# RWKV scan inverse kept as compact 32x32 blocks

## The diff under test

The inverse and its helpers are kept as [128, 4, 32] instead of [128, 4, 64]: for each head only the two diagonal 32x32 blocks, one per 32 partitions. Levels 2 to 16 are done by `blocks`, four 32x32 products on the diagonal tiles of the array for each head pair, in place of two 64x64 ones. Level 32 is done by `crossed`, two 32x32 products per pair, from a kept copy of the off-diagonal block (`across`), so that it needs no mask. GpSimd masks only four levels, on half the columns, and has a new operation, `spread`, which places the two blocks in a full 64x64 matrix (`whole`) that the last subtraction completes and `solve` uses. VectorE reads the scores with two copies and an add in place of one copy. Elementwise work on the inverse (masks, copies out of PSUM, subtractions, transposes) covers half the elements.

```diff
+def blocks(pe, out, lhsT, rhs):
+    for g in range(P // H):
+        r = slice(H * g, H * g + H)
+        ins = pe.matmul(out[r], lhsT[r], rhs[r], start=True, stop=True)
+    return ins
+
+def crossed(pe, out, lhsT, rhs, half):
+    for side in range(2):
+        r, o = C * side + H * half, C * side + H * (1 - half)
+        ins = pe.matmul(out[o:o + H], lhsT[r:r + H], rhs[r:r + H], start=True, stop=True)
+    return ins
...
     def lower(n, lv):
...
             for hp in range(HP):
-                ins = quad(pe, m.place(d, 0, 0, hp), m.lt(d, n_lv * n + lv)[:, hp, :], m.inv(d)[:, hp, :])
+                if lv < n_lv - 1:
+                    ins = blocks(pe, m.u_place(d, hp), m.lt(d, lv)[:, hp, :], m.inv(d)[:, hp, :])
+                else:
+                    ins = crossed(pe, m.u_place(d, hp), m.across(d, n)[:, hp, :], m.inv(d)[:, hp, :], d)
...
             for hp in range(HP):
-                ins = quad(pe, packed(m.new_place(d, hp), b), m.u(d)[:, hp, :],
-                           picked(m.inv_t(d, n)[:, hp, :], b, 1 - d))
+                if lv < n_lv - 1:
+                    ins = blocks(pe, packed(m.new_place(d, hp), b), m.u(d)[:, hp, :],
+                                 picked(m.inv_t(d, n)[:, hp, :], b, 1 - d))
+                else:
+                    ins = crossed(pe, m.far_place(d)[:, hp, :], m.u(d)[:, hp, :], m.inv_t(d, n)[:, hp, :], 1 - d)
...
+    def spread(n):
+        for d in range(2):
+            pool.wait_ge(sem["inv_kept"], 2 * ((n_lv - 1) * n + n_lv - 2) + d + 1)
+            pool.tensor_tensor(m.whole(d).rearrange("p h (a n) -> p h a n", a=2),
+                               m.inv_t(d, n)[:, :, None, :].broadcast_to([P, HP, 2, H]),
+                               m.const("half")[:, None, :, None].broadcast_to([P, HP, 2, H]), ALU.mult) \
+                .then_inc(sem["spread"], s.one("spread"))
...
     def read_scores(n, d):
         dve.wait_ge(sem["scored"], s.next("scored"))
...
-        dve.tensor_copy(m.at(d), scored(d, 3, "K")).then_inc(sem["at_out"], s.one("at_out"))
-        dve.scalar_tensor_tensor(m.inv_t(d, n), scored(d, 3, "K"), -1.0, mask("up1" if d == 0 else "lo1"), ALU.mult, ALU.mult) \
+        near, far = scored(d, 3, "K")[:, :, H * d:H * d + H], scored(d, 3, "K")[:, :, H * (1 - d):H * (1 - d) + H]
+        own, other = m.const("half")[:, d:d + 1], m.const("half")[:, 1 - d:2 - d]
+        dve.tensor_copy(m.across(d, n), far)
+        dve.tensor_scalar(m.at(d), near, own, None, ALU.mult).then_inc(sem["dve_step"], s.one("dve_step"))
+        dve.tensor_tensor(m.mats_br(d, n), scored(d, 3, "R"), mask("upto" if d == 0 else "from"), ALU.mult)
+        dve.wait_ge(sem["dve_step"], s.made("dve_step"))
+        dve.scalar_tensor_tensor(m.at(d), m.across(d, n), other, m.at(d), ALU.mult, ALU.add) \
+            .then_inc(sem["at_out"], s.one("at_out"))
...
+        dve.wait_ge(sem["at_out"], s.made("at_out"))
+        dve.scalar_tensor_tensor(m.inv_t(d, n), m.at(d), -1.0, mask("up1" if d == 0 else "lo1", H), ALU.mult, ALU.mult) \
             .then_inc(sem["dve_step"], s.one("dve_step"))
```

More of the change, by code:

```diff
@@ L26 @@
 C = 64
+H = C // 2
 HP = 4
@@ L105 @@
           ("cos", 256), ("sin", 256), ("reset", 512),
-          ("before", 64), ("after", 64), ("upto", 64), ("from", 64), ("lo1", 64), ("up1", 64)] + \
-         [(f"lo{b}", 64) for b in LEVELS] + [(f"up{b}", 64) for b in LEVELS] + \
-         [("ident64", 64), ("head_sum", 32), ("head_rows", 128)]
+          ("before", 64), ("after", 64), ("upto", 64), ("from", 64), ("lo1", 32), ("up1", 32)] + \
+         [(f"lo{b}", 32) for b in LEVELS[:-1]] + [(f"up{b}", 32) for b in LEVELS[:-1]] + \
+         [("ident64", 64), ("half", 2), ("head_sum", 32), ("head_rows", 128)]
 CCOL = {}
@@ L117 @@
 PHASE_COLS = 3200
+SPARE = PHASE + 2272
 SEMAPHORES = [
@@ L1533, in lower, with join @@
         for d in range(2):
-            pe.wait_ge(sem["lt_out"], s.next("lt_out"))
+            if lv < n_lv - 1:
+                pe.wait_ge(sem["lt_out"], s.next("lt_out"))
             pe.wait_ge(sem["joined" if lv else "masked"], s.next("joined" if lv else "masked"))
             for hp in range(HP):
-                ins = quad(pe, m.place(d, 0, 0, hp), m.lt(d, n_lv * n + lv)[:, hp, :], m.inv(d)[:, hp, :])
+                if lv < n_lv - 1:
+                    ins = blocks(pe, m.u_place(d, hp), m.lt(d, lv)[:, hp, :], m.inv(d)[:, hp, :])
+                else:
+                    ins = crossed(pe, m.u_place(d, hp), m.across(d, n)[:, hp, :], m.inv(d)[:, hp, :], d)
             ins.then_inc(sem["u_done"], s.one("u_done"))
-    def join(n, b):
+    def join(n, lv):
+        b = LEVELS[lv]
         for d in range(2):
@@ L1578, in solve @@
             for hp in range(HP):
-                ins = quad(pe, m.place(d, 2, 1, hp), m.inv_t(d, n)[:, hp, :], m.z(d)[:, hp, :])
+                ins = quad(pe, m.place(d, 2, 1, hp), m.whole(d)[:, hp, :], m.z(d)[:, hp, :])
             ins.then_inc(sem["sa_done"], s.one("sa_done"))
@@ L1609, in rwkv_scan_pe @@
             outputs(n - 1)
-        join(n, LEVELS[0])
+        join(n, 0)
         b_rows(n)
@@ L1614, in rwkv_scan_pe @@
             scores_q(n + 1, 0)
-        join(n, LEVELS[1])
+        join(n, 1)
         if more:
@@ L1621, in rwkv_scan_pe @@
             ada_rows_pe(s, m, 0, 4 + n)
-        join(n, LEVELS[2])
+        join(n, 2)
         if more:
@@ L1627, in rwkv_scan_pe @@
             ada_turn_pe(s, m, 0, 4 + n)
-        join(n, LEVELS[3])
+        join(n, 3)
         pe.wait_ge(sem["mods_copied"], min(5 + n, ADA_HALVES))
@@ L1633, in rwkv_scan_pe @@
         keyed(n)
-        join(n, LEVELS[4])
+        join(n, 4)
         solve(n)
@@ L1658, in lower @@
             act.wait_ge(sem["u_done"], s.next("u_done"))
-            copy(m.u(d), m.part(d, 0, 0)).then_inc(sem["u_out"], s.one("u_out"))
+            copy(m.u(d), m.u_part(d)).then_inc(sem["u_out"], s.one("u_out"))
     token_rows(0, [0])
@@ L1692, in rwkv_scan_pool, with masked @@
     n_lv = len(LEVELS)
-    for n in range(STEPS):
-        for lv, b in enumerate(LEVELS):
-            at = n_lv * n + lv
+    def masked(n, levels):
+        for lv in levels:
             for d in range(2):
@@ L1698, in rwkv_scan_pool @@
                     pool.wait_ge(sem["at_out"], s.next("at_out"))
[L1699 to L1702, removed]
+                if n:
+                    pool.wait_ge(sem["u_done"], 2 * (n_lv * (n - 1) + lv) + d + 1)
+                mask = m.const(("up" if d == 0 else "lo") + str(LEVELS[lv]))
+                pool.tensor_tensor(m.lt(d, lv), m.at(d), mask[:, None, :].broadcast_to([P, HP, H]), ALU.mult) \
                     .then_inc(sem["lt_out"], s.one("lt_out"))
+    def spread(n):
[5 more added lines that the diff above has]
+                .then_inc(sem["spread"], s.one("spread"))
+    masked(0, range(n_lv - 1))
+    for n in range(STEPS):
+        if n + 1 < STEPS:
+            masked(n + 1, range(1))
+        spread(n)
+        if n + 1 < STEPS:
+            masked(n + 1, range(1, n_lv - 1))
 def rwkv_scan_dve(s, m):
@@ L1711, in rwkv_scan_dve, with mask @@
         dve.memset(m.state(d), 0.0).then_inc(sem["state"], s.one("state"))
-    def mask(name, h=HP):
-        return m.const(name)[:, None, :].broadcast_to([P, h, C])
+    def mask(name, w=C):
+        return m.const(name)[:, None, :].broadcast_to([P, HP, w])
     def scored(d, bank, of):
@@ L1725, in read_scores @@
         if n:
-            dve.wait_ge(sem["lt_out"], 2 * n_lv * n)
-        dve.tensor_copy(m.at(d), scored(d, 3, "K")).then_inc(sem["at_out"], s.one("at_out"))
-        dve.scalar_tensor_tensor(m.inv_t(d, n), scored(d, 3, "K"), -1.0, mask("up1" if d == 0 else "lo1"), ALU.mult, ALU.mult) \
+            dve.wait_ge(sem["lt_out"], 2 * (n_lv - 1) * n)
+        near, far = scored(d, 3, "K")[:, :, H * d:H * d + H], scored(d, 3, "K")[:, :, H * (1 - d):H * (1 - d) + H]
[6 more added lines that the diff above has]
+            .then_inc(sem["at_out"], s.one("at_out"))
+        if n == 0:
+            read_queries(n, d, 1).then_inc(sem["dve_step"], s.one("dve_step"))
+            dve.wait_ge(sem["dve_step"], s.made("dve_step"))
+            dve.memset(m.far_place(d), 0.0)
+        dve.wait_ge(sem["at_out"], s.made("at_out"))
+        dve.scalar_tensor_tensor(m.inv_t(d, n), m.at(d), -1.0, mask("up1" if d == 0 else "lo1", H), ALU.mult, ALU.mult) \
             .then_inc(sem["dve_step"], s.one("dve_step"))
-        dve.tensor_tensor(m.mats_br(d, n), scored(d, 3, "R"), mask("upto" if d == 0 else "from"), ALU.mult)
-        if n == 0:
-            read_queries(n, d, 1)
     def first_inverse(n, d):
         dve.wait_ge(sem["dve_step"], s.made("dve_step"))
-        dve.tensor_tensor(m.inv_t(d, n), m.inv_t(d, n), mask("ident64"), ALU.add) \
+        dve.tensor_tensor(m.inv_t(d, n), m.inv_t(d, n), mask("ident2", H), ALU.add) \
             .then_inc(sem["dve_step"], s.one("dve_step"))
@@ L1745, in join @@
         dve.wait_ge(sem["n_done"], s.next("n_done"))
```

(57 more changed lines are left out.)

## What the kernel has to compute

```python
def wkv_scan(r, decay, k, v, kk, b, s0, reverse):
    ...
    def step(s, inp):
        r_t, w_t, k_t, v_t, kk_t, b_t = inp
        sa = jnp.einsum('bhvk,bhk->bhv', s, -kk_t)
        s = s * w_t[:, :, None, :] + sa[..., None] * b_t[:, :, None, :] + v_t[..., None] * k_t[:, :, None, :]
        return s, jnp.einsum('bhvk,bhk->bhv', s, r_t)

    s, ys = lax.scan(step, s0, xs, reverse=reverse)
```

## Baseline

| | |
|---|---|
| time, median of 3 | 2128.45 us |
| the profiled execution's own span | 2127.0 us |
| TensorE busy (matmuls) | 2082.4 us, 98% |
| TensorE weight loads busy | 1693.6 us, 80% |
| VectorE busy | 1297.3 us, 61% |
| ScalarE busy | 509.9 us, 24% |
| GpSimd busy | 159.7 us, 8% |
| products of `quad` (L1478), first and last start | 266.5 and 482 us |
| mean of a 128x128 weight load (L318) | 191 ns |

### Profiler output for the unedited kernel

How to read it: one execution, slowest core, us unless ns; L and a number is a source line. 1 busy time by engine, 2 the same in 40 slices (tenths; PEclk the granted TensorE clock), 3 DMA queues, 4 the chain that set the end, 5 groups by cost and what they waited for, 6 DMA issues and landing times.

```text
span 2127.0 us, 38228 instructions
## 1 busy us (share of the span) xinstructions
PE 2082.4 (98%) x16530; PEld 1693.6 (80%) x16530; DVE 1297.3 (61%) x2509; ACT 509.9 (24%) x1072; POOL 159.7 (8%) x180
## 2 busy tenths in 40 slices
PE   8999899999999999999999999999999999999999
PEld 6854589994688888875666667899998777789999
DVE  4647755544688787856545564488552554239874
ACT  2224732231200000004434443100012243302100
POOL 0002123220000000001211131000000000000000
PEclk9999999999999999999999999999999999999999
DMA  8221012201444433342212122445445522344553
GB/s 340 86 79 60 21 64 93 82 13 40 157 150 154 160 134 126 134 181 93 79 60 79 61 84 74 178 159 180 167 166 201 191 97 84 116 158 143 176 174 124
DMA packets 42417, 261.62 MB, mean 123 GB/s; under 512 B 5112, under 2 KB 6792, under 8 KB 14089
## 3 DMA queue, kind: packets, MB, share of 16 engines
q1 hardware_dynamic: 38448, 249.59, 33.2%
q10 hardware_dynamic: 2904, 6.40, 0.8%
q0 software_dynamic: 896, 3.18, 0.5%
HBM read 257.54 MB, written 1.08 MB: 122 GB/s over the span
## 4 chain that ended last, share of the span: by engine, by line
PE 54%; DVE 1%; ACT 0%; issue 0%; ACTq 0%; DVEq 0%
PE pairs L318 16%; PE pairs L1933 12%; PE pairs L187 9%; PE pairs L2970 4%; PE bank L318 3%; PE pairs L2060 1%; PE pairs L2898 1%; PE bank L2036 1%; PE bank L2026 1%; PE bank L2882 1%; PE bank L2001 1%; PE bank L1971 1%; PE bank L2010 0%; PE bank L2476 0%; PE bank L1984 0%; PE bank L2028 0%
## 5 line engine op out<-in xcount | busy, mean ns | idle before, releaser
L1933 PE MATMUL pairs<-h_sb,ring_sb 128*128 128x512 f32 (+1 forms) x784 | 264.3, 492 | 0.0
L1933 PEld LDWEIGHTS pairs<-h_sb,ring_sb 128*128 128x128 f32 x784 | 147.6, 191 | 105.6 <-issue 94.5
L187 PE MATMUL pairs<-h_sb,ring_sb 128*128 128x256 f32 (+1 forms) x720 | 221.6, 466 | 0.9 <-DVE h_sb L739 0.9
L187 PEld LDWEIGHTS pairs<-h_sb,ring_sb 128*128 128x128 f32 x720 | 135.3, 190 | 84.4 <-issue 72.7
L318 PE MATMUL pairs<-mid 128*128 128x128 f32 (+1 forms) x1304 | 197.1, 306 | 0.0
L318 PEld LDWEIGHTS pairs<-mid 128*128 128x128 f32 x1304 | 179.4, 191 | 10.1
L318 PE MATMUL bank<-mid 128*128 128x256 f32 x544 | 122.0, 379 | 0.0
L318 PE MATMUL pairs<-h_sb,ring_sb 128*128 128x128 f32 (+1 forms) x784 | 118.2, 303 | 3.3 <-ACT h_sb L653 2.7
L318 PEld LDWEIGHTS bank<-mid 128*128 128x128 f32 x544 | 103.4, 190 | 14.1
L318 PEld LDWEIGHTS pairs<-h_sb,ring_sb 128*128 128x128 f32 x784 | 106.0, 193 | 10.7 <-ACT h_sb L653 2.9
L399 DVE TENSOR_TENSOR mid<-ring_sb 128x512 f32<-128x512 f32 (+1 forms) x105 | 71.7, 683 | 66.0 <-PE pairs L318 40.2
(11 more groups left out here) (564 smaller groups left out, 3609.1 us busy)
## 6 DMA issues: line engine op xcount, KB each, us to landing
ring_sb<-weights SPq DMA_DIRECT2D x217, 1024.0 KB, 4.8
lora_w<-side SPq DMA_DIRECT2D x32, 512.0 KB, 3.6
g_up_w<-gates SPq DMA_DIRECT2D x16, 256.0 KB, 3.8
x_sb<-tokens ACTq DMA_DIRECT2D x1, 2048.0 KB, 11.7
mid<-bias_table POOLq DMA_DIRECT2D x1, 1536.0 KB, 9.0
const_table<-consts ACTq DMA_DIRECT2D x1, 1200.0 KB, 9.0
const_table<-cond_rows SPq DMA_DIRECT2D x1, 1024.0 KB, 10.0
mid<-bias_table POOLq DMA_DIRECT2D x1, 1024.0 KB, 11.8
```

Source lines behind the costliest of these rows:

```text
L187: last = pe.matmul(out, w[:, k, c, :], rhs(j * kt + k), start=(j == 0 and k == 0), stop=(j * kt + k == k_end - 1))
L1933: ins = pe.matmul(m.pairs[:, at % 2, c, 0:T], w[:, k, c, :], m.h[:, k, TOK - T:TOK], start=(k == 0), stop=(k == 7))
```

## Measured

Run time went up by 2.2%.

The changed kernel takes 2178.34 us (median of 4 runs, 2174.13 to 2181.6) where the kernel before takes 2129.09 (now the median of 4 runs as well): the ratio is 1.0223, 95% interval 1.0205 to 1.0241. It is slower by 2.2%, about 49 us. The profiled execution spans 2172.2 us.

A forecast was written before the change was run, and what follows sets the result against it. The prediction took TensorE's queue to bound the scan: minus 7 us for level 32, minus 10 for the other 128 groups, plus 3 for waits on the scores, in sum minus 14, so 2114 us, range 2095 to 2174.

The forecast's parts named there:

- TensorE limits the scan: Scan: TensorE is the limit, busy for 25.86 and all 26.00 of 26 us in two middle stretches.
- 128 groups would take between 0.24 and 0.46 us with 32 records: Other `lower` and `join` groups, doubled to 32 records: minus 28 us to nothing; at some 0.38 us each, minus 10 us.
- level 32 saves 7 us: Level 32 in the scan: 32 groups keep 16 records, drop from 0.46 to about 0.24 us each, minus 7 us.
- the longer reading of the scores costs 3 us: VectorE's longer score reading delays `join` of level 16; TensorE may wait 0.5 us in 7 steps, plus 3 us.
- The other side: Scan: 29 ns per record is an issue floor whatever the tile; plus 59 us at most, near 2175; slower 0.31.

## Afterwards

### Why the prediction was wrong

**The main cause.** The changed kernel is 49 us slower because it gives TensorE 4096 more instructions in the scan (32 matmul records and 32 weight loads in each of 128 groups, where there were 16 and 16), and instructions come in blocks of 256 that start at least 3.3 us apart, as a rule 3.75 us. By this estimate the scan's 63 blocks need 236 us, and TensorE has 212 us of work; before, 47 blocks needed 176 us, and it had 209. TensorE is idle for 42 us more than before, with stops in the middle of groups, at a block's end after 127 records. Six blocks come late behind weight tiles, and the stops there sum to 18 us, where they were under 3 us before. With eight products on 64x64 tiles in each of these groups instead of 16 on 32x32 tiles, so with half the instructions in them, and all else as changed, TensorE was busy in the scan for 209.6 us, as in the changed kernel (211.8), and yet the kernel took 2132.5 us: 39 us of idle time were gone. Nor do the 32x32 tiles make the idle time: with the same 16 products as bf16, a load and a matmul each instead of two and two, the kernel took 2124.9 us, with 25 us less idle time, though also with 24 us less work. With the instructions put back as one-column products it took 2172.7 us; of the 51 us that this added to the scan only 16 were idle time, 19 the one-column products themselves, and the rest came with a lower clock.

**That TensorE limits the scan, since it is busy for all of it.** Right before the change, but with little room. A group's records had a pace of 29 ns, which fits their 64-column loads as the limit, and 127 of them last 3.7 us, as long as a block of instructions takes to come. In such stretches the two limits stood side by side, and the busy time shows only one; over the whole scan a block had 4.6 us. With the 16 products as bf16, TensorE had 20.5 us less work than before the change, at an unchanged number of instructions, and the whole kernel gained 5. TensorE's idle time in the scan rose by 17.5 us instead: 11 us more at the ends of blocks, nearly all behind weight tiles, and 6 us more for other engines.

**That 128 groups would take between 0.24 and 0.46 us with 32 records, for which 0.38 was assumed.** This is the step that failed. As array time the lower bound was nearly right: groups start 0.28 us apart, 8.8 ns per record, so the four tiles do work side by side, and groups with the same 32 streamed columns had taken 0.46 us with 64-column loads, which fits the load as their limit. 128 groups at 0.18 us less are 23 us saved; 86 more switches between tile sizes, at about 0.12 us each, take some 10 back. By this estimate minus 10 us was a fair price for the array, by luck: the groups were taken as too slow, and the switches were left out. What failed is that the step priced a group by the array alone and left out how the instructions get there. Instead of minus 10 us, these groups cost about 46 us (2178.3 less the 2132.5 us with eight products in their place). In these 46 us are by estimate some 10 us of busy time that come with the lower clock (0.90 for 0.97), and they hide most of the array's saving.

**That level 32 saves 7 us.** It keeps its number of instructions and was not measured alone. The kernel with eight products has that saving and ended 0.14% above the kernel before, so no gain is to be seen. In its trace two of these groups with the switch behind them take 0.53 us (352.28 to 352.81), so a group takes about 0.2 us, even less than the 0.24 assumed; but they bring 32 more switches between tile sizes, some 4 us, which the sum left out.

**That the longer reading of the scores costs 3 us.** The kernel with eight products has all the other engines' new work and took 3 us more than the kernel before, so the size is borne out as a sum with what level 32 saves; the two aren't told apart.

**The other side: a floor of 29 ns per record, up to plus 59 us, 2175 us.** The time was right within 4 us, and the mechanism wrong. There is no such floor for one record, since 32 of them start in 0.28 us. But a block every 3.75 us is 29 to 30 ns per record on average, near the floor that the rival had assumed. The limit holds for a block, not for a group, and over a third of the idle time came from late blocks, so that the two times met so closely is partly luck. The floor of 25 ns from start to start that the Trainium skill states (TensorE: Matmul & The Clock Gate, "Wait — 56ns, not 53.3ns?") doesn't hold here across four tiles.

**The range** ended at 2174 us and missed by 4. It took that rival with a floor a little lower, and had nothing for blocks that come late behind weight tiles: with the tiles cut to 64 KB the changed kernel took 22.5 us less, the kernel before only 5.1 us less.

**What stays open.** Why two blocks can't come closer than 3.3 us isn't shown; the trace shows a packet start some 1.1 us after TensorE goes on (413.55 to 414.7 us in the scan after), and TensorE go on some 2.5 us after the packet starts (417.25). How the 49 us divide between the stops and the lower clock wasn't measured apart: with the weight tiles cut, both changed together. How much the 118 more switches between tile sizes, about 0.12 us each, would cost with instructions in plenty wasn't measured either; the 14 us that they come to are an estimate.

### What to carry to other kernels

Smaller products on more tiles save array time and cost instructions, and each change of the tile size costs about 0.12 us. Before such a change, count the instructions of the stretch: records of matmuls and weight loads, 256 to a block, and compare the time of 127 f32 records with the distance of the instruction packets (3.3 to 3.8 us here). If the stretch is already near it, less work for the array gains little (here 5 us for 20) until the instructions are fewer too. Idle time put down to "issue" that starts in the middle of a group, at a constant number of records, is the mark of it; large DMAs in such a stretch make single blocks late, here by some 3 us.

### What the runs showed of the hardware

- f32 records of 32x32 products on the four diagonal tiles start 8.8 ns apart on average (32 in 0.28 us), with 32 and with 16 streamed columns alike; of 64x64 products on two tiles, 29 ns (16 in 0.46 us).
- An instruction packet of 16 KB starts 3.3 us after the one before at the soonest, in both kernels. Behind two 1 MB tiles, with 84% of the DMA time taken, the distance was 6.1 to 7.0 us; with these tiles cut to 64 KB, 3.4 to 4.2 us.
- A switch between 64x64 and 32x32 tiles costs TensorE about 0.12 us (a `quad` group with 16 one-column records ahead 0.85 us, of which the group 0.46 and the records 0.14).
- The granted clock of the scan fell from 0.99 to 0.90 as the engine stood still for a fifth of the time, with stretches at 1.2 GHz; with bf16 products it was 0.89, and the kernel 2.5% faster all the same. So the clock by itself isn't what made the changed kernel slow. It isn't free either: in the changed kernel's scan a record took 36 ns of busy time on average at 1.2 GHz and 24.5 ns at 2.4 GHz.
